# Layer B's two attention phases in one unrolled block, and the next block's first rows and output weights read in the last slots of both attentions

### Which function is being tuned?

```python
# layer A: differential attention, 8 heads x 2 maps of 64, block-causal in chunks of 64 frames
w = p[:, :, 0] - lam * p[:, :, 1];  o = einsum('bhqk,bkhe->bqhe', w, v)
h = h + (rmsnorm(o, subln_a) * (1 - lam_init)) @ w_o_a
h = h + square(relu(rmsnorm(h, norm_mlp[0]) @ w_up[0])) @ w_down[0]
# shared projection of the stream h: keys, values and log forget values of layer B
bk, bv, fl = split(rmsnorm(h, norm_kv) @ w_kvf);  blogf = log_sigmoid(fl + b_f)
c_all = cumsum(concat(cache_b_logf, blogf), axis=1)
# layer B: forgetting attention (fox), 16 heads of 64, causal per frame
s = (q @ k.T) * 64**-0.5 + cq[..., :, None] - ck[..., None, :];  o = softmax(mask(s)) @ v
h = h + o @ w_o_b
h = h + square(relu(rmsnorm(h, norm_mlp[1]) @ w_up[1])) @ w_down[1];  y = rmsnorm(h, norm_final)
```

### Which lines change?

`prompt_attention` and `decode_attention` and the two clears behind them are gone. In their place `fused_fox` does both in one unrolled block of 32 slots, built as fa is, with a bank order of its own (`fox_uses`). In a slot it has 17.5 uses of the four banks in the mean, where fa has 12.75. All copies of transposed weights are on ACT, three of the four key copies and all output copies on DVE; the forget bias of the decode keys is added by two products with a 128-row selection matrix for each pair of key tiles (`hsr`, `cb`), and the output rows of a stream are stored straight from a block-diagonal tile by eight DMAs of POOL. The keys' and queries' first head pair is read at the end of kv.

The cumulated log forget, of the prompt rows and of the caches, is worked out in `project_phase "kv"` beside the third of its six pieces, with the room of `core.h`; `h` therefore goes to `h_scratch` at m0's end and m1 reads it from there.

In the last slots of fa and of the new block, SP reads the next post_phase's first two quarters of `w_o` and its first two row tiles into the room of `core.h` (`ahead=True`), and fa and m0 have no clear between them. m0 and m1 take these in place of loads of their own.

```diff
+        def row_at(r):
+            return h[:, 3 * r, :] if r < A else rows[:, r % 2, :]
+
+        def w_at(n):
+            return h[:, 1 + n, :].rearrange("p (k n) -> p k n", k=KP) if n < A else ow[:, n % 2]
...
             def load_h(r):
+                if r < 2 * A:
+                    sp.wait_ge(s_tp if r % 3 == 0 else s_olo, (2, 1, 2, 4)[r])
                 sp.dma_start(h[:, r, :], rows_in(r)).then_inc(s_h[r], 16)
...
+                    sp.wait_ge(s_de, (STEPS - 1) * ND + 2 * r + 5)
+                    sp.dma_start(rows_out(r), h[:, r, :]).then_inc(s_y[r % 2], 16)
...
+            b, n = use["kq", PAIRS - 1, 3]
+            sp.wait_ge(s_fill[b], n + 1)
+            for x in range(2):
+                sp.dma_start(core.h[:, 1 + x, :].rearrange("p (k n) -> p k n", k=KP), w_next[:, 0:HALF].rearrange(
+                    "(k p) n -> p k n", p=P)[:, x * KP:(x + 1) * KP, :]).then_inc(core.s_ahead[2 + x], 16)
+            for r in range(2):
+                i = 2 * (4 * (PAIRS - 1) + r) + 1
+                sp.wait_ge(s_od[i % 4], 16 * (i // 4 + 1))
+                sp.dma_start(core.h[:, 3 * r, :], o_rows[r * P:(r + 1) * P, :]).then_inc(core.s_ahead[r], 16)
...
+def fox_uses():
...
+    for n in range(SLOTS):
+        d, *more = decode_steps(n)
+        uses += keys(d, 0)
+        if n:
+            uses.append(("O", n - 1, 0))
+        uses += turned(n, 0, 0)
+        if n:
+            uses.append(("O", n - 1, 1))
+            uses.append(("R", n - 1, 0))
+        uses += keys(d, 1)
+        uses += turned(n, 1, 0)
+        if n // 4 + 1 < PAIRS:
+            uses.append(("kq", n // 4 + 1, n % 4))
+        uses += probs(d)
+        uses += scored(d)
+        if n:
+            uses.append(("R", n - 1, 1))
+        uses += turned(n, 0, 1)
+        uses += turned(n, 1, 1)
+        for e in more:
+            uses += keys(e, 0) + keys(e, 1) + probs(e) + scored(e)
+    uses += [("O", SLOTS - 1, 0), ("O", SLOTS - 1, 1), ("R", SLOTS - 1, 0), ("R", SLOTS - 1, 1)]
...
+            for i, v in enumerate((q_rows[SEQ:ROWS, :], k_new)):
+                sp.dma_start(new[:, i, :], v).then_inc(s_new, 16)
+            load_k(0)
+            load_k(1)
+            load_v(0)
+            load_c(0)
+            sp.dma_start(vc[:, VR - 1, :], core.hsel).then_inc(s_hs, 16)
+            for x in range(2):
+                for a in range(4):
+                    sp.dma_start(cb[32 * a + 16 * x:32 * a + 16 * x + 16].bitcast(F32),
+                                 cum[x].rearrange("(c a h) k -> a h c k", h=16, a=4)[a]).then_inc(s_cb, 16)
+            load_kq(1, 0)
...
+            def store_new(b):
+                pool.wait_ge(s_do, b + 1)
+                rows = o_rows[SEQ + b * NQ:SEQ + (b + 1) * NQ, :].rearrange("q (g j m e) -> j m q g e", g=2, j=4, m=2)
+                for j in range(4):
+                    for m in range(2):
+                        r0 = 32 * j + 16 * m
+                        pool.dma_start(rows[j, m], obd[r0:r0 + NQ, :, 64 * m:64 * m + 64]).then_inc(s_ost, 16)
...
+            for j in range(4):
+                dup(0, j)
+            for x, tile in enumerate((klo, q2b)):
+                pool.wait_ge(s_dup, 8)
+                if x:
+                    pool.wait_ge(s_one1, 1)
+                pool.tensor_copy(tile[64:P, 1].rearrange("p a b -> p (a b)"),
+                                 core.const[64:P, C_AUX + x:C_AUX + x + 1].to_broadcast([64, 2 * SEQ])).then_inc(s_one1, 1)
+            pool.wait_ge(s_one1, 2)
+            pool.wait_ge(s_hs, 16)
+            pool.tensor_copy(hsr[:].rearrange("p a g c -> p (a g c)"), vc[:, VR - 1, :]).then_inc(s_hsr, 1)
...
+                if b == 0 and pair == 0:
+                    pe.wait_ge(s_hsr, 1)
+                    pe.wait_ge(s_cb, 128)
+                for g in range(2):
+                    if pair == 4:
+                        pe.matmul(out[:, g * P:(g + 1) * P], core.ident,
+                                  core.const[:, W0 + 112 - b * NQ:W0 + 112 - b * NQ + P],
+                                  start=g == 0, stop=False, skip_group_check=True)
+                    pe.matmul(out[:, g * w:(g + 1) * w], hsr[:, b % 4, g, :],
+                              cb[:, b // 4, 2 * pair * P:2 * pair * P + w],
+                              start=g == 0 and pair < 4, stop=False, skip_group_check=True)
...
+            for n in range(SLOTS):
+                d, *more = decode_steps(n)
+                scores(n, 0, 0)
+                keys(d, 0)
+                if n:
+                    values(n - 1, 0)
+                scores(n, 1, 0)
+                scores(n, 0, 1)
+                weights(n, 0, 0)
+                if n:
+                    values(n - 1, 1)
+                    rows_back(n - 1, 0)
+                scores(n, 1, 1)
+                keys(d, 1)
+                weights(n, 1, 0)
+                if n // 4 + 1 < PAIRS:
+                    kq_unit(n // 4 + 1, n % 4)
+                decode_probs(d)
+                pair_scores(d)
+                step_values(d)
+                if n:
+                    rows_back(n - 1, 1)
+                weights(n, 0, 1)
+                weights(n, 1, 1)
+                for e in more:
+                    keys(e, 0)
+                    keys(e, 1)
+                    decode_probs(e)
+                    pair_scores(e)
+                    step_values(e)
+            values(SLOTS - 1, 0)
+            values(SLOTS - 1, 1)
...
+            for n in range(SLOTS):
+                d, *more = decode_steps(n)
+                if d < 32:
+                    keys_out(act, copy, d // 4, 2 * (d % 4), 0)
+                exp(n, 0, 0)
+                if d % 4 == 0 and d >= 4:
+                    decode_exp(d // 4 - 1)
+                exp(n, 1, 0)
+                weights_out(act, copy, n, 0, 0)
+                exp(n, 0, 1)
+                weights_out(act, copy, n, 1, 0)
+                if n // 4 + 1 < PAIRS:
+                    kq_high(n // 4 + 1, n % 4)
+                exp(n, 1, 1)
+                probs_copy(d)
+                decode_back(d)
+                weights_out(act, copy, n, 0, 1)
+                decode_end(d)
+                weights_out(act, copy, n, 1, 1)
+                for e in more:
+                    decode_front(e)
+                    decode_middle(e)
+                    probs_copy(e)
+                    decode_back(e)
+                    decode_end(e)
+
+
...
+                if forget and n == 7:
+                    for b in range(NB):
+                        sp.dma_start(lf[:, :, b * 16:(b + 1) * 16],
+                                     logf_cache[b].rearrange("(t p) h -> p t h", p=P)).then_inc(s_lf, 16)
...
+            def forget_turned(r):
+                if r == 1:
+                    pe.wait_ge(s_lf, 16 * NB)
+                    for t in range(CT):
+                        ins = pe.transpose(cache_T[:, t // 4, t % 4 * P:(t % 4 + 1) * P], lf[:, t, :], core.ident)
+                    ins.then_inc(s_ct, 1)
+                if r == 3:
+                    pe.wait_ge(s_cv, 2)
+                    pe.matmul(facc[:, 0, :], lbd, core.const[:, C_FRAME:C_FRAME + NQ], start=True, stop=True).then_inc(s_ct, 1)
+                    for t in range(RT - 1):
+                        ins = pe.transpose(prompt_T[0:16, t // 4, t % 4 * P:(t % 4 + 1) * P], z[:, t, :], core.ident)
+                    ins.then_inc(s_ct, 1)
...
+            def cache_cumulated():
+                dve.wait_ge(s_ct, 2)
+                for x in range(2):
+                    dve.wait_ge(s_cv, 2 + x)
+                    dve.tensor_tensor_scan(ca[:, x * HALF:(x + 1) * HALF], cache_T[:, x, :], zero[:, 0:HALF],
+                                           ca[:, HALF - 1:HALF] if x else 0.0, ALU.add, ALU.add).then_inc(s_cv, 1)
+                dve.tensor_tensor_scan(cn, facc[:, 0, :], zero[:, 0:NQ], 0.0, ALU.add, ALU.add).then_inc(s_cv, 1)
...
+                sp.wait_ge(s_cv, 10)
+                sp.dma_start(cum.rearrange("a p k -> p a k"), ch).then_inc(s_cd, 16)
+                sp.wait_ge(s_cv, 14)
+                sp.dma_start(cum_parts, cp).then_inc(s_cd, 16)
...
-        prompt_attention(nc, core, "pb", True, q, kv["bk_p"], kv["bv_p"], fp, cum_parts, ao)
-        core.clear_semaphores()
-        decode_attention(nc, core, "db", True, q[SEQ:ROWS, :], kv["bk_s"], kv["bv_s"], cbk, cbv, fs,
-                         a["cache_b_logf"], cum, ao)
-        core.clear_semaphores()
+                          forget=(wkv[:, 2 * D:2 * D + 16], a["b_f"], fp, fs, a["cache_b_logf"], cum, cum_parts))
+        fused_fox(nc, core, "fb", q, kv["bk_p"], kv["bv_p"], kv["bk_s"], kv["bv_s"], cbk, cbv, cum, cum_parts, ao,
+                  a["w_o_b"].rearrange("n d e -> (n d) e"))
```

More of the change, by code:

```diff
@@ L238, in _ @@
                 sp.wait_ge(s_gc, 32)
+            if forget:
+                sp.wait_ge(s_cv, 10)
+                sp.dma_start(cum.rearrange("a p k -> p a k"), ch).then_inc(s_cd, 16)
+                sp.wait_ge(s_cv, 14)
```

(35 more changed lines are left out.)

1377 lines of the change are left out of this document (623 added, 754 removed).

### What does the profiler show before the change?

One profiled execution on the slowest core, in us unless ns is written; L12 is line 12 of the kernel. 1 busy time (PEld: TensorE's weight loads), 2 busy tenths in 40 slices (PEclk: granted clock), 3 DMA queues, 4 the chain that ended last, 5 costly groups with the idle time before them and its releaser, 6 DMA issues. The chain is left out here.

```text
span 3650.3 us, 56709 instructions
## 1 busy us (share of the span) xinstructions
PE 3386.5 (93%) x22218; PEld 2931.3 (80%) x22218; DVE 1669.8 (46%) x2754; ACT 1091.0 (30%) x2082; POOL 564.5 (15%) x340
## 2 busy tenths in 40 slices
PE   8998999789999999996999788859969999999998
PEld 6887888668999999995888677746658899999997
DVE  5423788654444444444121466624423444444445
ACT  3002777533211112213010266623322211122212
POOL 2121122221112112111111000000011122122121
PEclk9999999989999999998999899969989999999999
DMA  4234777340111111101222433257751111111111
GB/s 154 95 108 145 236 234 238 113 168 29 41 46 46 34 46 46 34 23 50 69 79 75 91 77 82 53 137 278 269 190 64 35 46 37 43 46 36 45 52 52
DMA packets 239751, 341.61 MB, mean 94 GB/s; under 512 B 92432, under 2 KB 158512, under 8 KB 239600
## 3 DMA queue, kind: packets, MB, share of 16 engines
q1 hardware_dynamic: 217968, 300.84, 26.1%
q10 hardware_dynamic: 17424, 29.97, 2.2%
q0 software_dynamic: 4224, 8.92, 0.8%
HBM read 295.69 MB, written 43.98 MB: 93 GB/s over the span
## 5 line engine op out<-in xcount | busy, mean ns | idle before, releaser
L901 DVE SCALAR_TENSOR_TENSOR h_rows<-m_dn,m_factor,h_rows 128x512 f32<-128x512 f32 x576 | 429.0, 751 | 311.7 <-PE m_dn L146 311.7
L144 PE MATMUL m_dn<-m_wa,m_wb 128*128 128x512 f32 x1152 | 449.3, 390 | 0.4
L146 PE MATMUL m_dn<-m_wa,m_wb 128*128 128x512 f32 x1152 | 449.0, 390 | 0.0
L145 PE MATMUL m_dn<-m_wa,m_wb 128*128 128x512 f32 x1152 | 448.7, 390 | 0.0
L885 DVE TENSOR_TENSOR m_rows<-m_rows 128x384 f32<-128x384 f32 x192 | 165.6, 862 | 455.9 <-ACT m_rows L774 455.9
L144 PE MATMUL m_up<-b_xt_hi,m_wa 128*128 128x384 f32 x768 | 259.4, 338 | 7.4 <-DVE m_wb L891 4.5
L144 PE MATMUL m_up<-c_xt_hi,m_wa 128*128 128x384 f32 x768 | 257.8, 336 | 7.4 <-DVE m_wb L891 4.5
L628 POOL TENSOR_TENSOR m_wa<-m_up_raw,m_wa 128x2048 fp32r<-128x2048 f32 x32 | 148.1, 4628 | 744.6 <-ACT m_wa L764 744.6
L145 PE MATMUL m_up<-b_xt_lo,m_wa 128*128 128x384 f32 x768 | 258.7, 337 | 0.0
L146 PE MATMUL m_up<-b_xt_hi,m_wa 128*128 128x384 f32 x768 | 258.7, 337 | 0.0
L146 PE MATMUL m_up<-c_xt_hi,m_wa 128*128 128x384 f32 x768 | 257.3, 335 | 0.0
(11 more groups left out here) (321 smaller groups left out, 6838.4 us busy)
## 6 DMA issues: line engine op xcount, KB each, us to landing
fa_k_tiles<-in_cache_a_k SPq DMA_DIRECT2D x64, 512.0 KB, 3.8
fa_v_tiles<-in_cache_a_v SPq DMA_DIRECT2D x64, 512.0 KB, 5.5
m_up_raw<-in_w_up SPq DMA_DIRECT2D x32, 1024.0 KB, 5.5
m_dn_raw<-in_w_down SPq DMA_DIRECT2D x32, 1024.0 KB, 4.9
db_k_tiles<-in_cache_b_k SPq DMA_DIRECT2D x64, 512.0 KB, 4.7
db_v_tiles<-in_cache_b_v SPq DMA_DIRECT2D x64, 512.0 KB, 4.2
qkv_w_raw<-in_w_qkv_a SPq DMA_DIRECT2D x24, 512.0 KB, 3.8
m_rows<-o_scratch SPq DMA_DIRECT2D x18, 512.0 KB, 3.7
```

What stands on the lines that cost most here:

```text
L144: pe.matmul(out, lh, rh, start=start, stop=False)
L145: pe.matmul(out, lh, rl, start=False, stop=False)
L146: return pe.matmul(out, ll, rh, start=False, stop=stop)
L901: dve.scalar_tensor_tensor(hc, dns[n % 3], r2[:, r:r + 1], hc, ALU.mult, ALU.add).then_inc(s_de, 1)
```

### How long did it take before?

| what | value |
|---|---|
| median of 3 runs | 3642.13 us (3638.36 to 3660.02) |
| profiled execution | 3651.96 us; its span 3650.3 us |
| mean granted TensorE clock | 0.965 of full speed |
| PE busy | 3386.5 us, 93% of the span |
| DVE, ACT, POOL busy | 1669.8, 1091.0 and 564.5 us |
| DMA | 341.6 MB, 94 GB/s over the span |

### Did it help?

Faster: a run takes 5.3% less time than it did.

The changed kernel takes 3451.23 us (median of 4 runs, 3449.14 to 3454.22) where the kernel before takes 3646.63 (4 runs, 3638.36 to 3660.02): the ratio is 0.9467, its 95% interval 0.9439 to 0.9494. Run once more it took 3453.9, the ratio 0.9471 (0.9449 to 0.9493). The forecast was 3440, range 3404 to 3495.

A forecast was written before the change was run, and what follows sets the result against it. PE was taken as the bound. Layer B -203 (new block 446 us), m0 -5.5, kv and the rest +3 gave -205.5: 3446.5 us from the profiled execution, 3436.6 from the median, said as 3440, range 3404 to 3495.

The forecast's parts named there:

- PE's side, +45: New block: PE's extra transposes and forget bias products, less the selection products, cost 45 us over fa (+44 to +65).
- The exponentials, +10: New block: decode exponentials between the two heads' first exponentials make PE wait every fourth slot, +10 us (0 to 21).
- rival 2: Block ends and exponentials: 9 us idle gone at both places, decode exponentials hidden, to 3412 us; chance 0.12.
- The beginning, +6: New block's start: loads of `cb`, the selection matrix and POOL's copies delay decode scores 6 us over fa (0 to 12).
- The ends: Behind the new block: fa's idle stretch, taken as the unrolled block's own, repeats; 14.3 us to m1's first load (3 to 18).
- Post phases: Early loads shorten the fronts: m0 by 5.5 us (0 to 12), m1's first product 11.1 after its first load, gain 7.3.
- kv, +2.5: kv: 16 transposes and a small product on PE cost 2 us, DVE's scans and casts 0.5.
- The scans' bound of +6: kv: upper bound, 6 us, for DVE's scans delaying output rows in the shared queue; 0.5 was taken.
- Rival 1: New block: PE reaches pb's 88.8% busy, not fa's 97.6%, +43 us, to 3483; chance 0.18 with what lies around it.
- rival 3: m0's and m1's fronts: early loads give nothing, +5 and +7 us, to 3452; counted within the main case's 0.60.
- rival 4: New block: banks run in lock step, at 1.25 us a use 3690 us; chance 0.01 past the median and 1%.

The follow-up runs named there:

- e8_decode_after_prompt: The changed kernel with all of the new block's decode steps in its last slot, only prompt work in the slots before: 3563.14 us, ratio 0.978.
- e3_no_decode_bias: The changed kernel without the 80 products that add the forget bias to the decode scores, so that bias is left out: 3445.16 us, ratio 0.9454.
- e4_stores_off_pool: The changed kernel with the new block's 128 output stores issued by ScalarE and SyncE instead of GpSimd: 3442.79 us, ratio 0.9453.
- e1_no_early_loads: The changed kernel with m0 and m1 loading their first rows and output weights themselves, not the attention blocks ahead: 3464.63 us, ratio 0.9511.
- e2_three_banks: The changed kernel with the new block's transposes and results taking turns in three PSUM banks instead of four: 3480.99 us, ratio 0.9559.

### Why was the prediction right, step by step?

**Where the 197 us of layer B come from.** The runs part them: the idle stretches gave 93.4 - 45.9 = 47.5. Of the 149.5 us that pb's and db's own time shrank, 584.8 - 547.2 = 38 are there without interleaving (there are fewer products for bias, scores and output rows; how much each gives was not tried), 112 come with it. The prediction did not need these parts, since it started from fa, which has the same interleaving. How badly they are priced from pb and db shows in the expectation of `e8_decode_after_prompt`: 85 us for the leaner code where 38 came, 65 for interleaving where 112 came, and only the sum fitted.

**PE's side, +45: too small, by 9.** Steady slots cost 52.1 - 45.0 = 7.1 us a pair of heads more than fa's, 43.1 in the six pairs between the first and the last, where +45 is 5.6 a pair. The last four slots and what stands behind them cost only 3.5 more. With the first pair at the steady price that is 54. The transposes are priced right (eight take 0.87 to 0.90 here too); left out were the values (1152 products of 0.061 us, 24 in 1.46, for fa's 576 of 0.113, 16 in 1.81: +0.7 a pair) and short waits ahead of output rows and bias products, 0.1 to 0.3 us each. `e3_no_decode_bias` shows that not all of this is PE's own work.

**The exponentials, +10: wrong.** Slots 4, 8, 12 are the shortest, and moving the exponentials made it worse. That they are hidden was part of rival 2. The two errors cancel, 45 + 10 for 54, and that was luck.

**The beginning, +6: 9.6.** First scores come 12.8 us after the start for 8 (+4.8), the first exponential another 1.5 later, and the first four slots take 77.5 - 67.1 = 10.4 more than fa's in the kernel before, where four later ones take 7.1 (+3.3). The first decode scores come 25.6 us after the start, where 23 was forecast. The bounds, 0 to 12, held it. POOL's wait for DVE's two fills, which the forecast put within them, cost nothing at the first scores: the fills end at 2044.07, POOL's second copies start at 2044.39, and the first scores wait for the forget values until 2054.32. Together the block is 449 us (2041.5 to 2490.5) for the forecast 446.

**The ends.** I repeated fa's idle stretch as the unrolled block's own. It came back, but it is GpSimd's: 12.2 us for 128 DMAs. The step had the size nearly right and the owner wrong: with the stores off GpSimd (`e4_stores_off_pool`) the same unrolled block passes 3.8 us to m1's first load where it passed 17.3. The forecast of 14.3 to m1's first load measured 16.4 from the same point (2490.5); 2.6 us more are the 0.082 for each of the 32 more DMAs, which the sum had only as issues, and 0.4 less is the clear. Rival 2, that the clear was the cause, is refuted: the clear went at m0 and took 1.3 us with it.

**Post phases.** m0 -5.1 (3.8 in front, 1.3 behind fa) for -5.5. m1's front 12.1 for 11.1, as the third quarter landed after 5.8 us, not 5.

**kv, +2.5: between 0.2 and 2.7.** kv's products take 339.4 us for 339.2 in the executions set side by side, with DVE busy 75.1 for 63.5; but nine of the thirteen with this kv took 340.9 to 341.9, and of the kernel before there is one, so the forecast is neither borne out nor refuted. The scans' bound of +6 is out. From its first product on, m0 takes the same to 0.1 us in spite of its stores of `h`, and m1 1.1 us more; executions differ by more than that (m0 954.2 to 958.2, m1 928.7 to 931.4), so neither is told apart from nothing.

**The sum.** -196.9 (layer B with m1's front) - 5.1 (m0) + 0.2 (kv) + 1.1 (m1) - 1.1 (qkv and fa up to its last PE work, neither changed there) = -201.8 for a measured -201.7 and a forecast -205.5. Rival 1 is out by the slots and PE's 96.4%, rival 3 by `e1_no_early_loads`, rival 4 by `e2_three_banks`.

### What carries over to other kernels?

Price a fused block from a fused block of the same kernel, not from the parts that it replaces: what interleaving fills (112 us here, a fifth of the parts' time) can't be read from the parts' busy shares. Where one engine is 96% busy, look at how close the next limit lies before pricing a saving: here half of it was given to the bank's turn. And place DMA issues by what stands behind them in their queue: the same stores left fa at 382 to 385 us on GpSimd and made it 34 us longer ahead of ScalarE's exponentials, but on GpSimd they are paid at the block's end. Where a step repeats a measured gap, ask first whose gap it is.

### What was not expected of the hardware?

An unrolled block ended 0.56 us + 0.082 us for each DMA that GpSimd had issued in it after its last store had landed: 0.6, 5.8, 8.4 and 11.0 us for none, 64, 96 and 128 (0.9 for none in fa), with no DMA moving and every engine idle. Every execution with 96 or 128 and without a clear repeats its figure to 0.02 us. The looped pb with 64 does not show it (1.8 us with a clear). What GpSimd does in that time the trace doesn't show.
